# A new order of loads and work for the first slab of a hybrid decoder block

**Profiler page.** The page is one execution under the profiler, slowest core; times in us unless marked ns, Lnnn a source line. Parts: engine busy times, 40 slices in busy tenths (PEclk is TensorE's granted clock), DMA queues, the critical chain, the costliest instruction groups (busy, mean ns, idle before and its releaser), DMA issues.

```text
span 465.7 us, 7214 instructions; the slowest of 8 cores (460.9 to 465.7 us)
## 1 busy us (share of the span) xinstructions
PE 395.4 (85%) x2296; PEld 191.8 (41%) x2296; DVE 276.4 (59%) x395; ACT 168.2 (36%) x268; POOL 132.6 (28%) x186
## 2 busy tenths in 40 slices
PE   0047759787999999995999999996999998899994
PEld 0035335343444444541444445442444444344441
DVE  2145987868676563699576744698354436632245
ACT  3164434440456423512365424321341414322222
POOL 6110432340235513201224522112325160122212
PEclk9999988998999999999999999999999999999998
DMA  8999789999105000313204000317000000360004
GB/s 162 236 196 255 110 124 215 171 166 181 49 2 182 0 1 0 121 63 129 98 0 182 0 1 1 137 77 238 2 1 1 2 2 0 135 227 0 1 0 180
DMA packets 18259, 42.50 MB, mean 91 GB/s; under 512 B 1328, under 2 KB 5936, under 8 KB 18224
## 3 DMA queue, kind: packets, MB, share of 16 engines
q0 software_dynamic: 9008, 13.24, 19.0%
q1 hardware_dynamic: 9216, 28.82, 17.9%
HBM read 46.90 MB, written 8.39 MB: 119 GB/s over the span
## 4 chain that ended last, share of the span: by engine, by line
PE 66%; DVE 17%; issue 7%; DMA 4%; ACT 2%; POOL 2%; DVEq 1%; POOLq 0%; ACTq 0%; SPq 0%
PE ps L547 35%; PE ps L680 8%; PE ps L648 6%; PE ps L659 6%; PE ps L559 5%; DMA sb_xa<-x_c 3%; PE ps L608 3%; DVE sb_qkf L833 2%; DVE sb_t L831 2%; DVE sb_t L829 2%; DVE sb_kZ L847 2%; PE ps L624 1%; PE ps L572 1%; ACT sb_xs L717 1%; DVE sb_sz L918 1%
## 5 line engine op out<-in xcount | busy, mean ns | idle before, releaser
L547 PE MATMUL ps<-sb_hT,sb_w_in 128*128 128x512 bf16 (+1 forms) x968 | 216.9, 375 | 10.6 <-DVE sb_qkf L833 9.6
L547 PEld LDWEIGHTS ps<-sb_hT,sb_w_in 128*128 128x128 bf16 x968 | 91.4, 98 | 116.8 <-issue 17.7
L510 POOL TENSOR_TENSOR sb_mT<-sb_sg 128x512 bf16<-128x512 f32 x32 | 42.5, 1329 | 149.0 <-DVE sb_sg L932 149.0
L680 PE MATMUL ps<-sb_w_out,sb_mT 128*128 128x512 bf16 x256 | 58.7, 379 | 1.5 <-DVE sb_xa L948 1.5
L928 DVE SCALAR_TENSOR_TENSOR sb_sg<-sb_sg,ps 128x512 f32<-128x512 f32 x32 | 21.9, 684 | 49.5 <-PE ps L648 49.5
L559 PE MATMUL ps<-sb_w_in,sb_hT 128*128 128x128 bf16 (+1 forms) x264 | 41.0, 302 | 7.0 <-DVE sb_qkf L833 3.7
L762 ACT ACTIVATE sb_sg<-ps 128x512 f32<-128x512 f32 x32 | 19.1, 596 | 76.7 <-POOL sb_mT L510 65.3
L902 DVE TENSOR_TENSOR sb_PT<-sb_PT,sb_msk 128x1024 bf16<-128x1024 bf16 x32 | 26.8, 837 | 32.7 <-ACT sb_PT L748 32.7
L748 ACT ACTIVATE sb_PT<-ps 128x1024 bf16<-128x1024 f32 x32 | 32.7, 1020 | 16.9 <-PE ps L608 16.7
L572 PE MATMUL ps<-sb_idb,sb_xs 128*128 128x128 bf16 x136 | 12.4, 245 | 30.0 <-ACT sb_xs L717 28.7
L810 DVE TENSOR_TENSOR sb_hT<-ps,sb_cst 128x1024 bf16<-128x1024 bf16 x17 | 20.6, 1220 | 28.6 <-PE ps L572 28.6
(11 more groups left out here) (87 smaller groups left out, 444.5 us busy)
## 6 DMA issues: line engine op xcount, KB each, us to landing
sb_xa<-x_c SPq DMA_DIRECT2D x20, 512.0 KB, 7.0
sb_ro<-x_c SPq DMA_DIRECT2D x12, 512.0 KB, 6.3
sb_w_in<-w_in_l POOLq DMA_DIRECT2D x2, 2048.0 KB, 41.5
out_c<-sb_ro SPq DMA_DIRECT2D x8, 512.0 KB, 2.7
out_c<-sb_xa SPq DMA_DIRECT2D x7, 512.0 KB, 2.9
sb_w_in<-w_in_l POOLq DMA_DIRECT2D x3, 1024.0 KB, 45.3
sb_w_out<-w_out_l POOLq DMA_DIRECT2D x1, 2048.0 KB, 57.6
sb_w_out<-w_puT_l POOLq DMA_DIRECT2D x1, 1024.0 KB, 25.1
```

Source lines behind the costliest of these rows:

```text
L510: e.tensor_tensor(out=mT[:, st[2], :], in0=sg0[:, :], in1=sg1[:, :], op=ALU.add).then_inc(sem("pool_m"), 1)
L547: mm = e.matmul(bank(bankof[st], n), lhsT=w_in[:, kc, c0:c0 + 128], rhs=hT[s % 2][:, kc, 0:n], start=(kc == 0), stop=(kc == 7))
L680: mm = e.matmul(bank(y + h), lhsT=mT[:, kc, t * 128:(t + 1) * 128], rhs=w_out[:, kc, h * 512:(h + 1) * 512], start=(kc == 0), stop=(kc == 7))
```

**Starting point.**

| what | value |
|---|---|
| time, median of 3 runs | 468.66 us (467.84 to 469.25) |
| the profiled execution | 467.54 us, span 465.7 us on its slowest core |
| busy over the span: TensorE, VectorE, ScalarE, GpSimd | 395.4, 276.4, 168.2, 132.6 us |
| TensorE by fortieths of the span (11.6 us each), in tenths | 0047759787999999995999999996999998899994 |
| the 16 DMA engines, same slices | 8999789999105000313204000317000000360004 |
| halo's x (512 KB), issue to landing | 4.3 us |
| x tiles (512 KB) to the first pair of buffers up to 180 us | 12.5 us median of 8 |

**Computes.**

```
h = rms_norm(x, norm_gain)                        # x: (2, 8192, 1024) f32
pool_u, pool_z, q, k, v, attn_z, gates = split(h @ w_in)
                                # 512, 512, 512, 128, 128, 512, 2 x 1024 columns
pooled = trailing means of pool_u over 2, 4, 8, 16 tokens, minus pool_u
pooled = (pooled per group @ pool_w) * pool_scale
pool_branch = (pooled * silu(pool_z)) @ w_branch_pool
q, k   = rope(q), rope(k)       # 8 query heads, 2 key heads of 64
o      = attention over a window of 128 keys with a learned sink per head
attn_branch = (o * silu(attn_z)) @ w_branch_attn
merged = sigmoid(gates[0]) * pool_branch + sigmoid(gates[1]) * attn_branch
y      = rms_norm(x + merged @ w_out, final_gain)
```

**Modification.** Slab 0's four x tiles are the first loads; the keys' and values' weights are issued after the third tile's statistics, the queries', pooling map's and attention gate's after the fourth's. The halo's x waits for the keys' weights, slab 1's x for the attention gate's. A new `head` does all of slab 0's stage A before the halo's tile matters; for slab 0 and the halo the scaling of x moves from ScalarE (CP) to VectorE (CPV), and squares write to scratch that no transpose holds. All eight folds go to ScalarE (FA). A new `b0` replaces stage B of slab 0: its pooling gate (PZ) comes two tiles after the scores, and its first two tiles run before slab 1's stage A begins. During the head any free PSUM bank may be taken. Statistics have 8 columns in place of 4, the masks and the sinks' exponentials are prepared later, and the output weights are issued from inside `b0`.

```diff
+    def head():
+        for t in range(NT):
+            pl.add("SQ", 0, t)
+            pl.add("CPV", 0, t)
+            if t > 0:
+                chunk("TR", 0, t - 1)
+        chunk("TR", 0, 3)
+        chunk("QK", 0, 4)
+        for t in range(NT):
+            chunk("V", 0, t)
+        pl.add("SQ", HALO, 0)
+        pl.add("CPV", HALO, 0)
+        chunk("QK", 0, 0)
+        chunk("TR", HALO, 0)
+        chunk("QK", 0, 1)
+        chunk("QK", HALO, 4)
+        chunk("V", HALO, 0)
+        chunk("QK", 0, 2)
+        chunk("QK", 0, 3)
+        for kc in range(8):
+            chunk("FA", 0, kc)
+        for g in range(4):
+            chunk("HP", HALO, g)
+        chunk("PU", 0, 0)
+        pl.any_bank = False
+
+    def b0():
+        for t in range(NT):
+            pl.give(pl.two("S", 0, t, 0))
+            chunk("Z", 0, t)
+            if t > 0:
+                chunk("FT", 0, t - 1)
+            yield
+            pl.give(pl.two("S", 0, t, 1))
+            if t > 1:
+                pz(0, t - 2)
+            if t != 1:
+                pl.add("PF", 0, max(t - 1, 0))
+            if t > 0:
+                chunk("PU", 0, t)
+            if t == 1:
+                pl.add("WOUT")
+            yield ("qfree" if t == 3 else None)
+            pv = pl.two("PV", 0, t, 0)
+            yield
+            pl.add("PV1", 0, t)
+            pl.add("FD", 0, t)
+            pl.give(pv)
+            yield
+        chunk("FT", 0, 3)
+        pz(0, 2)
+        pl.add("PF", 0, 3)
+        yield
+        pz(0, 3)
         yield
...
-    pl.add("SQ", HALO, 0)
-    pl.add("CP", HALO, 0)
-    norm_tile(HALO, 0)
-    pl.add("WMID")
-    g1 = a1(1)
-    drive([chain(a1(0), a2(0))], g1)
-    pl.add("WLATE")
-    drive([b(0), g1], on_qfree=a2(1))
+    head()
+    gb = b0()
+    for _ in range(8):
+        next(gb)
+    drive([gb, a1(1)], on_qfree=a2(1))
...
             @block.sync
-                e.dma_start(out=xa[0][:, :], in_=x_h[:, :]).then_inc(sem("x0"), 16)
+                load_x(("LX", 0, 0))
                 e.dma_start(out=cst[:, :], in_=cst_d[:, :]).then_inc(sem("cst"), 16)
                 e.dma_start(out=qf[:, 0:128], in_=id_d[:, :]).then_inc(sem("id"), 16)
+                for t in range(1, NT):
+                    load_x(("LX", 0, t))
+                tables(0)
+                e.wait_ge(sem("w_kv"), 16)
+                load_x(("LX", HALO, 0))
...
+                e.wait_ge(sem("w_z"), 16)
...
             @block.gpsimd
-                wcols(C_K, 256, "kv")
-                wload(pw, pw_d[:, :, :], "pw")
-                wload(puT, puT_d[:, :, :], "puT")
-                wcols(C_Q, 512, "q")
-                wcols(C_Z, 512, "z")
...
                     if k == "SQ":
                         rstd(stat[st], "act_ss", nth[st])
+                        if st == ("SQ", 0, 2):
+                            wcols(C_K, 256, "kv")
+                        elif st == ("SQ", 0, 3):
+                            wcols(C_Q, 512, "q")
+                            wload(pw, pw_d[:, :, :], "pw")
+                            wload(puT, puT_d[:, :, :], "puT")
+                            wcols(C_Z, 512, "z")
+                        elif st == ("SQ", HALO, 0):
+                            wcols(C_PZ, 512, "pz")
+                            wload(w_bp[:, :, :], w_bp_d[:, :, :], "bp")
+                            wload(w_ba[:, :, :], w_ba_d[:, :, :], "ba")
+                            wcols(C_G0, 1024, "g0")
+                            wcols(C_G1, 1024, "g1")
+                    elif k == "WOUT":
+                        e.wait_ge(sem("pe_fa"), 8)
                         wload(w_out[:, :, :], w_out_d[:, :, :], "out")
...
             @block.vector
+                    if k == "CPV":
+                        x = ("LX",) + st[1:]
+                        n = xs_no[st[1:]]
+                        j = stat[("SQ",) + st[1:]]
+                        e.wait_ge(sem("pool_rstd"), j + 1)
+                        if n >= 2:
+                            e.wait_ge(sem("pe_hT"), n - 1)
+                        e.tensor_scalar(out=xs[n % 2][:, :], in0=xbuf[xslot[x]][:, :], scalar1=st_rs[:, j % NST:j % NST + 1],
+                                        scalar2=None, op0=ALU.mult).then_inc(sem("dve_xs"), 1)
```

More of the change, by code:

```diff
@@ L23 @@
 HALO = -1
+NST = 8
 LAST = (NS - 1, NT - 1)
@@ L41, in __init__ @@
         self.holder = {}
+        self.any_bank = True
     def add(self, *st):
@@ L51, in one @@
         for b in self.free:
-            if b >= 4:
+            if b >= 4 or self.any_bank:
                 break
@@ L99, in a1 @@
             pl.add("SQ", s, t)
[L100 to L103, removed]
         pl.add("CP", s, 0)
@@ L108, in a1 @@
         for t in range(NT):
-            norm_tile(s, t)
-            if t + 2 < NT and not head:
+            chunk("TR", s, t)
+            if t + 2 < NT:
                 pl.add("LX", s, t + 2)
                 pl.add("SQ", s, t + 2)
-            if s > 0 and 0 < t < 3:
+            if 0 < t < 3:
                 chunk("V", s, t - 1)
@@ L117, in a1 @@
             yield
[L118 to L130, removed]
+        chunk("V", s, 2)
+        yield
         chunk("QK", s, 4)
-        if s > 0:
-            chunk("V", s, 3)
+        chunk("V", s, 3)
         yield
@@ L139, in a2 @@
             chunk("QK", s, c)
-            yield ("pf" if (s == 0 and c == 1) else None)
+            yield
         yield
@@ L330, in build_program @@
         ro = [sb(f"ro{i}", [128, D], F32) for i in range(2)]
-        st_ss = sb("st_ss", [128, 4], F32)
-        st_ms = sb("st_ms", [128, 4], F32)
-        st_rs = sb("st_rs", [128, 4], F32)
+        st_ss = sb("st_ss", [128, NST], F32)
+        st_ms = sb("st_ms", [128, NST], F32)
+        st_rs = sb("st_rs", [128, NST], F32)
         st_half = sb("st_half", [128, 1], F32)
@@ L337, in build_program @@
         ps = es.enter_context(nc.psum_tensor("ps", [128, 8 * 512], F32))
-        xbuf = [xa[0], xa[1], ro[0], ro[1]]
+        xhalo = mT[:, 0:4, :].rearrange("p k t -> p (k t)").bitcast(F32)
+        xbuf = [xa[0], xa[1], ro[0], ro[1], xhalo]
         def bank(i, n=512):
@@ L351, in build_program @@
         FREES = {"TR": "dve_hT", "V": "act_v", "QK": "dve_cos", "HP": "dve_hist", "PU": "act_pu",
-                 "PZ": "dve_spz", "FA": "act_fold", "FB": "dve_fold", "Z": "dve_sz", "S": "act_exp", "PV": "dve_go", "FT": "act_goT",
+                 "PZ": "dve_spz", "FA": "act_fold", "Z": "dve_sz", "S": "act_exp", "PV": "dve_go", "FT": "act_goT",
                  "G0": "act_g0", "G1": "act_g1", "BP": "dve_bp", "BA": "dve_ba", "O": "dve_res"}
-        xslot, xload, xprev = {("LX", HALO, 0): 0}, {("LX", HALO, 0): 1}, {}
-        loads, last = [1, 0, 0, 0], [("LX", HALO, 0), None, None, None]
+        xslot = {("LX", HALO, 0): 4, **{("LX", 0, t): t for t in range(NT)}}
+        xload = {st: 1 for st in xslot}
+        xprev = {}
+        loads, last = [1, 1, 1, 1], [("LX", 0, t) for t in range(NT)]
         stores, out_no = [0, 0, 0, 0], {}
-        na = 1
+        na = 0
         for st in pl.steps:
             if st[0] == "LX":
[L364 to L368, removed]
+                i = st[2] if st[1] == 1 else na % 2
+                na += st[1] > 1
             elif st[0] == "LR":
@@ L378, in build_program @@
             last[i] = st
+        xs_no = {}
+        for st in pl.steps:
+            if st[0] == "TR":
+                xs_no[st[1:]] = len(xs_no)
         def tile_no(s, t):
@@ L401, in _, with load_x, tables @@
             def _(e):
-                e.dma_start(out=xa[0][:, :], in_=x_h[:, :]).then_inc(sem("x0"), 16)
+                def load_x(st):
+                    s, i = st[1], xslot[st]
+                    r0 = s * W + st[2] * 128
+                    src = x_h[:, :] if s == HALO else x_c[r0:r0 + 128, :]
+                    e.dma_start(out=xbuf[i][:, :], in_=src).then_inc(sem(f"x{i}"), 16)
+                def tables(s):
+                    c0 = 128 + s * W
+                    e.dma_start(out=cs[:, :], in_=cos_d[:, c0:c0 + W]).then_inc(sem("cs"), 16)
+                    e.dma_start(out=sn[:, :], in_=sin_d[:, c0:c0 + W]).then_inc(sem("sn"), 16)
+                load_x(("LX", 0, 0))
                 e.dma_start(out=cst[:, :], in_=cst_d[:, :]).then_inc(sem("cst"), 16)
                 e.dma_start(out=qf[:, 0:128], in_=id_d[:, :]).then_inc(sem("id"), 16)
-                e.dma_start(out=tf[:, 0:512], in_=msk_d[:, :]).then_inc(sem("msk"), 16)
+                for t in range(1, NT):
[3 more added lines that the diff above has]
+                load_x(("LX", HALO, 0))
                 e.dma_start(out=csh, in_=cos_d[:, 0:128]).then_inc(sem("csh"), 16)
                 e.dma_start(out=snh, in_=sin_d[:, 0:128]).then_inc(sem("snh"), 16)
+                e.dma_start(out=sz[:, :], in_=msk_d[:, :]).then_inc(sem("msk"), 16)
+                e.wait_ge(sem("w_z"), 16)
                 for st in pl.steps:
@@ L411, in _ @@
                         i, was = xslot[st], xprev[st]
```

(102 more changed lines are left out.)

21 lines of the change are left out of this document (3 added, 18 removed).

**Forecast.** The prediction took VectorE, not TensorE, to set the pace until about 111 us. Scores 16 to 20 us earlier, less 4 us, gave a shift of some 14 us reaching the end: 454.5 us, 80% range 447 to 462.

**Effect.** The kernel now needs 2.2% more time.

The changed kernel takes 479.36 us (479.19 to 480.58, 4 runs) against 468.96 us (467.84 to 470.49, 4 runs) for the kernel before beside it: a ratio of 1.0225, 95% interval 1.0191 to 1.0259, or 10.4 us more. The forecast was 454.5 us.

What follows compares the result with a forecast made beforehand.

Steps and rivals of the forecast that it cites:

- VectorE sets the pace before 111 us: Between slab 0's scores and about 111 us: VectorE limits, 14.95 and 16.71 us busy in two 20 us stretches; TensorE 14.56, 16.19.
- The scores begin at 47 to 52 us: Head of slab 0: with its x loaded first, the scores start at 47 to 52 us, 16 to 20 us earlier.
- the 4 us taken off: Slab 1's first transposes behind the query phase, five scalings on VectorE, two score tiles without slab 1: 4 us lost.
- what follows is the same work, so the shift reaches the end: After the scores of slab 0: unchanged work, so the shift of some 14 us reaches the kernel's end.
- A way to a slower kernel: Two lone score tiles go serial, slab 1's delayed transposes hold everything: 20 us lost against 14 won, about 475 us; slower 0.06.
- Transfers could refuse it: Weight loads: last weight lands at 118.5 us, queues near full; gate weights moved 14 us ahead still just arrive.

**Why the prediction was wrong.**

**The main cause.** The next slab's norm, transposes, keys and values (its stage A) had been interleaved with the first slab's scores from the first tile on, with its squares and first scalings done earlier still, while ScalarE was idle during the first slab's queries. The change put all of it behind two score tiles that run alone. When that work came, at 75 us, its squares, scalings and transposes held up the first slab's exponentials and scores: VectorE was busy for only 10.35 us from 75 to 100 us, against 21.10 us before, and met the delayed work in the next stretch, where TensorE waited 8.92 us for it. Put back in its old place (x issued 14 us earlier, interleaved from the first tile, squares and two scalings ahead of the scores), with everything else left as changed, the kernel took 467.1 us against 479.4 us with the change and 468.9 us before: the whole loss of 10.4 us. (That it also beat the kernel before is not shown: it has two readings, and the other's reach from 466.1 to 470.2 us.) The transfers alone gave 479.6 us, the order of the list alone 476.6 us in one reading, both 473.1 us; the squares and scalings were not moved without the other two.

**"VectorE sets the pace before 111 us" was right in the main.** That VectorE was busy for 31.66 us between 60 and 100 us does not show it, since TensorE was for 30.75. But of the chain of work that ended last, which the profile follows back, VectorE held 15.1 us of these 40 before the change and TensorE 11.7. The rest was spread over other engines and short gaps.

**"The scores begin at 47 to 52 us" was too early.** The keys came as forecast (22.51 us against about 21), but the query chunks could start only at 32.61 us, when their weights had landed 16.6 us after their issue. Roping the queries ended about 10.7 us earlier than before (its last product with the cosines at 50.43 instead of 61.09 us). Then the folds (the pooling map multiplied into the weights) and the pooling inputs of the halo, which stood ahead of the queries before, had to be done: between 52 and 60 us VectorE was busy for 0.70 us of 8, against 7.25 us before. The first mask came at 60.02 us instead of 66.75, so of the forecast 16 to 20 us some 7 were there. That hole is read from the traces; no run moved the folds alone.

**The step that failed is the 4 us taken off** for slab 1's transposes behind the queries, five scalings on VectorE and two score tiles without slab 1 beside them, with "what follows is the same work, so the shift reaches the end". The first mask and the next slab's first attention gate chunk stand, before and then after the change, at

```profile
66.75 0.68 DVE L902 TENSOR_TENSOR sb_PT<-sb_PT,sb_msk 128x1024 bf16<-128x1024 bf16 x1
115.88 1.89 PE L559 MATMUL ps<-sb_w_in,sb_hT 128*128 128x512 bf16 x8
```

```profile
60.02 1.21 DVE L980 TENSOR_TENSOR sb_PT<-sb_PT,sb_msk 128x1024 bf16<-128x1024 bf16 x1 [3.48 <-ACT sb_PT L816]
128.48 1.89 PE L619 MATMUL ps<-sb_w_in,sb_hT 128*128 128x512 bf16 x8
```

From the one to the other the kernel before took 115.88 - 66.75 = 49.1 us and the changed one 128.48 - 60.02 = 68.5 us. The term was 19.4 us, not 4. The work is the same, but each engine does its list in order, and the forecast gave the moved work a flat 4 us without asking what it stands between. On ScalarE four squares and four scalings now stand between exponentials (one is held from 74.69 to 79.48 us, and VectorE waits 5.64 us for it). On GpSimd the pooling sums delay a statistic (a wait of 4.67 us). On TensorE slab 1's transposes stand ahead of a score. In the chain that ended last between 60 and 100 us ScalarE's part rose from 1.2 to 8.1 us and GpSimd's from 3.2 to 5.4, while VectorE's fell from 15.1 to 6.5.

**The lead was not kept even with the loss mended.** With the three moves the last attention transpose came at 105.38 us, 5.2 us ahead of the kernel before, but slab 1's gate chunk at 115.92 us, where it had been (115.88). In between stood five chunks of TensorE (10.40 us) instead of two, because the pooling gate comes late in the changed list. So the forecast 454.5 us was out of reach by two terms: some 7 us won at the first mask instead of 16 to 20, and the stage behind it.

**A way to a slower kernel was named, with 6 chances in 100**: a serial chain over the two lone tiles with VectorE half idle, slab 1's delayed transposes then holding everything, 20 us lost against 14 won, about 475 us. The loss came at that size (19.4 us), and by the second half of this account. The first half did not happen: VectorE was busy for 10.76 of the 15 us from 60 to 75 us, in which the two tiles ran alone, against 10.56 us before. And some 7 us were won, not 14, which gave 479.4 us. The order of the steps was in the diff: squares and scalings of slab 1 between slab 0's exponentials could have been read there.

**"Transfers could refuse it" did not decide it, but was half right.** The last weight lands at 117.8 us as before (118.5), and the merge gates meet no wait for theirs. But when, besides the three moves, the pooling gate was put back to its early place, TensorE waited 5.12 us for that gate's weights until 64.6 us, the first mask came at 71.59 us, and the kernel, at 468.9 us, was no faster than the one before. So the late pooling gate, a suspect for the loss because of the five chunks, avoids a wait and is worth about 1.8 us (two readings of 467.1 us against nine with a median of 468.9 and none under 467.97).

**TensorE's clock fell as well.** Between 80 and 100 us the granted clock was 0.66 of full, a mean between its two levels of 1.2 and 2.4 GHz, against 1.00 before; eight matmuls of 512 columns took 3.53 us at 94.28 us and 1.89 us at 128.48. TensorE was busy for only 10.11 of those 20 us; with the work put back the clock was 0.83 at 16.30 us, and before the change 1.00 at 16.19. The Trainium skill, "TensorE: Matmul & The Clock Gate", Part 1, says that an idle array is gated to half its clock and that activity releases it; the traces agree. Over the whole span TensorE's busy time grew by 8.9 us (404.3 against 395.4), but between 58 and 130 us it mostly waited for VectorE. That the lower clock is a consequence and no cause of its own is argued from this; no run changed the clock alone.

**What to carry to other kernels.**

An earlier start is worth only what the stage behind it keeps. When work is moved, list for every engine with an in-order queue what now stands ahead of what, small operations on the idle engines first; those fillers can hold up the engines that set the pace. The longest wait in a trace may be a symptom: moving the work that waited (480.2 us against 479.4) gained nothing, while putting slab 1's work back ahead of it (467.1 us) brought back the whole loss.

**What was unexpected of the hardware.**

VectorE's four additions that write slab 1's keys took 5.11 us in the changed kernel, at 107.2 us, and 2.90 us, at 82.3 us, when slab 1's x came early and its stage A was interleaved from the first score on. In the first case GpSimd's sums ran from 105.58 to 110.98 us beside them, and only the fourth addition, at 111.62 us, took its usual 0.70 us; in the second no GpSimd work did. The Trainium skill, "SBUF — State Buffer", in the section on its two separate sides, says that VectorE operations with two SBUF inputs and GpSimd operations that read SBUF exclude each other from a shared pair of ports; the two durations agree with that, though no run here separated it from other causes.
